# Six pairs of gate units per layer as Strassen products of 2x2 blocks, with the weights there in four slots

## The chip, the cores and the metric

The kernel runs on one core of one Trainium2 chip. The metric is the time of one execution in device microseconds, as the median of several runs.

## The reference, cut to what matters

Two layers are computed for 512 prompt rows and 64 sample rows, which the kernel carries together as 576 tokens. One layer of the reference:

```python
proj = x @ w_in + b_in        # columns: q_a k_a v_a g_a q_b k_b v_b g_b q_idx k_idx w_idx r_a r_b
y_a = stick_breaking(q_a, k_a, v_a, ...) * silu(g_a)
y_b = sparse_attention(q_b, k_b, v_b, q_i, w_i, k_i, ...) * silu(g_b)
merged = sigmoid(r_a) * (y_a @ w_pa) + sigmoid(r_b) * (y_b @ w_pb)
x = layer_norm(ALPHA * x + merged @ w_out, ln_g, ln_b)
```

`x` has 1024 features, and `r_a` and `r_b` (the merge gates) have 1024 columns each. The change concerns the products `x @ w_in` for the last 768 columns of `r_a` and of `r_b`.

## The kernel before

Every dense product is split in three: the weight `w` is held as `w_hi` (a rounded copy) and `w_lo` (the rest), and `x` as `xT_hi` and `xT_lo`, both feature-major (8 blocks of 128 features by 576 tokens). TensorE (PE) forms hi\*hi, hi\*lo and lo\*hi. The work is cut in units of 128 output columns, listed in `UNITS`. One unit is two halves of 288 tokens, eight feature blocks each, three products each: 48 matmuls of 128x128 by 128x288 (`product`, L551, L559).

The end of each layer, called the tail here, is RA0, RA1, RB0, RB1, PR0, PR1 and then three times the same for the next pair: RA2, RA3, RB2, RB3, PR2, PR3 and so on to PR7. RA and RB are the gate units of `r_a` and `r_b`; PR is the product of the gated attention outputs `late_y_hi`/`late_y_lo` with `w_proj_a` and `w_proj_b`, two groups (i=0 and 1) of 24 matmuls. After the tail comes w_out (L915), eight units in two halves of four, whose first half writes columns 0 to 511 of five token tiles. Then each tile gets its residual and its norm, and layer 1 begins.

For each unit there are these steps, each on the queue of one engine, which executes in order:

- SyncE (SP) loads a chunk of two units (1 MB) into one of two `raw` slots, when POOL is through with the units that were in it (`weights`, L440).
- ScalarE (ACT) rounds the unit into `w_hi` (`head`, L966), which has two slots. It waits for the unit two before to be done on PE.
- GpSimd (POOL) writes `w_lo = raw - w_hi` (`rest`, L1760 and L1761, two instructions of 512 elements per partition).
- PE multiplies (`dense`, L563). Before each group it calls `wait_evacuated` (L542), which waits until the group two before has been read out of PSUM.
- For RA and RB, ACT evacuates the group through a sigmoid into `qy` (`evacuate`, L1074). For PR, VectorE (DVE) multiplies the gates in `qy` by PSUM (L1720, once per group, counted by `s_mul`), adds the two products (L1723), ACT rounds the sum into `late_m_hi` (L1320), and POOL forms `late_m_lo` (L1887).

`wait_evacuated` for the first group of PR1 reads, with `u` the unit of the group two before (PR0):

```python
if UNITS[u][0] == "PR":
    pe.wait_ge(s_mul, L * 16 + 2 * UNITS[u][1] + g - 2 - GROUP[u] + 1)
```

That is the first multiplication of PR0 on DVE. At the start of the tail DVE multiplies the attention outputs by their gates (L1692, `s_gate`), and computes the last two low parts of y (L1695), which wait for the ACT copies that stand behind the sigmoid of RB0. The queue of ACT there is: sigmoid of RA0, head of RB0, two copies of y; sigmoid of RA1, head of RB1, two copies; sigmoid of RB0, head of PR0, two copies; sigmoid of RB1, head of PR1.

In layer 0 DVE also scales and shifts the kept `x` (`scale_and_shift_x`, L1704 and L1708, ten instructions) between PR5 and PR6, on data that SP brings back from DRAM behind the weights of the third PR chunk (L474).

## Time and profile before

| | us |
|---|---|
| median of three runs | 1036.26 |
| lowest and highest | 1035.33, 1036.78 |
| the profiled execution | 1037.99 |
| its span, first to last instruction | 1036.0 |

The profiled execution is 1.99 us longer than its span and 1.73 us longer than the median. Its mean granted TensorE clock is 0.995. Busy times are sums of instruction lengths; matmuls are pipelined, so the length of one (about 0.30 us at 288 columns) is more than the distance between two. Distances are read from the starts in the timeline or from the length and the count of a stretch in the chain.

### The profile page before, as it was taken

The page shows a single profiled execution, that of the slowest core. Times are in us where ns is not written, and L with a number is a line of the kernel's source. Part 1 is how long each engine was busy: PE and PEld are TensorE (multiplying, and loading weights), DVE is VectorE, ACT ScalarE, POOL GpSimd, SP SyncE. Part 2 cuts the span into 40 slices and gives each one's busy share as a digit, 9 for nine tenths or more (in the row PEclk, how much of TensorE's full clock was granted, in tenths as well). Part 3 has the DMA queues.
Part 4 walks back from the last instruction along what each step waited for, and adds up shares of the span by engine and source line. Part 5 has one row for each costly group of instructions (what it writes and reads, how often), then busy time and mean ns, then how long its engine had stood idle before and what let it go on. Part 6 is the DMA issues. An engine that isn't in the chain of part 4 may idle for free.

```text
span 1036.0 us, 18876 instructions
## 1 busy us (share of the span) xinstructions
PE 1006.2 (97%) x7590; PEld 923.9 (89%) x7590; DVE 616.7 (60%) x1221; ACT 487.9 (47%) x843; POOL 520.0 (50%) x454
## 2 busy tenths in 40 slices
PE   6999999999999999999999999999999999999996
PEld 5888997888899999998888999787888999999975
DVE  7479995879963201351764899978898320110137
ACT  6564335659866322223126633466788542222220
POOL 2425455636656635556425265555465465545540
PEclk9999999999999999999999999999999999999999
DMA  7522542101121325233344134301111222342312
GB/s 233 188 61 74 170 142 87 37 7 42 52 72 41 124 83 187 79 96 116 93 167 126 42 94 127 128 2 43 42 42 42 82 82 82 113 152 82 113 50 91
DMA packets 70106, 95.45 MB, mean 92 GB/s; under 512 B 4474, under 2 KB 61284, under 8 KB 69380
## 3 DMA queue, kind: packets, MB, share of 16 engines
q1 hardware_dynamic: 66068, 82.68, 24.6%
q0 software_dynamic: 3776, 11.50, 3.3%
q8 instruction: 60, 0.98, 0.4%
q14 instruction: 26, 0.21, 0.1%
q10 hardware_dynamic: 176, 0.07, 0.0%
HBM read 79.47 MB, written 14.78 MB: 91 GB/s over the span
## 4 chain that ended last, share of the span: by engine, by line
PE 82%; DVE 13%; ACT 2%; issue 2%; DMA 0%; POOL 0%; DVEq 0%; ACTq 0%; POOLq 0%
PE ps L559 37%; PE ps L915 11%; PE ps L866 10%; PE ps L781 4%; DVE attn L1520 3%; DVE top L1517 3%; PE ps L583 3%; PE ps L760 2%; PE ps L802 2%; DVE attn L1493 2%; PE ps L841 2%; PE ps L820 2%; PE ps L742 2%; PE ps L607 1%; PE ps L729 1%
## 5 line engine op out<-in xcount | busy, mean ns | idle before, releaser
L1760 POOL TENSOR_TENSOR w_lo<-raw,w_hi 128x512 fp32r<-128x512 f32 x115 | 155.1, 1349 | 374.1 <-ACT w_hi L966 373.9
L559 PE MATMUL ps<-xT_hi,w_hi 128*128 128x288 f32 x864 | 256.9, 297 | 0.0
L559 PE MATMUL ps<-xT_hi,w_lo 128*128 128x288 f32 x864 | 255.2, 295 | 0.0
L559 PE MATMUL ps<-xT_lo,w_hi 128*128 128x288 f32 x864 | 255.1, 295 | 0.0
L966 ACT ACTIVATE w_hi<-raw 128x1024 fp32r<-128x1024 f32 (+1 forms) x116 | 121.3, 1047 | 109.9 <-PE ps L559 71.2
L559 PEld LDWEIGHTS ps<-xT_hi,w_hi 128*128 128x128 f32 x864 | 162.7, 188 | 1.6 <-issue 1.1
L559 PEld LDWEIGHTS ps<-xT_lo,w_hi 128*128 128x128 f32 x864 | 162.8, 188 | 0.0
L559 PEld LDWEIGHTS ps<-xT_hi,w_lo 128*128 128x128 f32 x864 | 162.7, 188 | 0.0
L1761 POOL TENSOR_TENSOR w_lo<-raw,w_hi 128x512 fp32r<-128x512 f32 x115 | 157.3, 1368 | 0.0
L1720 DVE TENSOR_TENSOR qy<-qy,ps 128x576 f32<-128x576 f32 x32 | 24.1, 754 | 204.0 <-PE ps L559 204.0
L1074 ACT ACTIVATE qy<-ps,bias 128x576 f32<-128x576 f32 x33 | 24.5, 742 | 126.5 <-PE ps L559 126.4
L1854 POOL TENSOR_TENSOR attn<-attn 128x1024 f32<-128x1024 f32 (+1 forms) x24 | 54.2, 2260 | 54.8 <-DVE attn L1628 54.8
L866 PE MATMUL ps<-xT_hi,w_hi 128*128 128x288 f32 x256 | 77.8, 304 | 0.0
L559 PE MATMUL ps<-late_y_hi,w_lo 128*128 128x288 f32 x256 | 75.7, 296 | 0.0
L559 PE MATMUL ps<-late_y_lo,w_hi 128*128 128x288 f32 x256 | 75.7, 296 | 0.0
L559 PE MATMUL ps<-late_y_hi,w_hi 128*128 128x288 f32 x256 | 75.6, 295 | 0.0
L866 PE MATMUL ps<-xT_lo,w_hi 128*128 128x288 f32 x256 | 75.4, 294 | 0.0
L866 PE MATMUL ps<-xT_hi,w_lo 128*128 128x288 f32 x256 | 75.3, 294 | 0.0
L1628 DVE TENSOR_TENSOR_SCAN attn<-attn 128x512 f32<-128x512 f32 (+4 forms) x72 | 70.7, 1035 | 1.9 <-ACT attn L1248 1.8
L1517 DVE MAX8 top<-attn 128x8 f32<-128x512 f32 (+3 forms) x116 | 63.6, 548 | 3.9
L1831 POOL TENSOR_TENSOR attn<-mask,bias_near 128x256 f32<-128x256 bf16 (+2 forms) x80 | 48.6, 620 | 33.8 <-DVE row_min L1538 32.1
L1520 DVE MATCH_REPLACE8 attn<-top,attn 128x512 f32<-128x512 f32 (+3 forms) x116 | 61.4, 529 | 0.0
(229 smaller groups left out, 2366.8 us busy)
## 6 DMA issues: line engine op xcount, KB each, us to landing
raw<-in_w_in SPq DMA_DIRECT2D x44, 1024.0 KB, 5.2
raw<-in_w_out SPq DMA_DIRECT2D x8, 1024.0 KB, 4.9
x_kept<-x_nat SPq DMA_DIRECT2D x2, 2560.0 KB, 11.1
x_nat<-x_kept SPq DMA_DIRECT2D x2, 2560.0 KB, 11.7
raw<-in_w_proj_a SPq DMA_DIRECT2D x8, 512.0 KB, 3.5
raw<-in_w_proj_b SPq DMA_DIRECT2D x8, 512.0 KB, 4.6
x_nat<-in_x_prompt SPq DMA_DIRECT2D x4, 512.0 KB, 5.3
out<-stage POOLq DMA_DIRECT2D x8, 256.0 KB, 4.9
```

Of the source, the lines that this page charges most:

```text
L559: last = mm(out, a, b[:, HALF * half:HALF * (half + 1)], start=(k == 0 and i == 0), stop=(k == n - 1 and i == 2))
L781: last = mm(ps[:, 7, 0:HALF], a[:, k, :], b[:, k, cols], start=(k == 0 and i == 0), stop=(k == 7 and i == 2))
L866: last = mm(ps[:, 4 + n % 2, 0:HALF], a[:, k, :], b[:, k, cols], start=(k == 0 and i == 0), stop=(k == 7 and i == 2))
L915: last = mm(ps[0:nt, bank, :], a[:, 2 * q + k, t0:t0 + nt], b[:, k, :], start=(first and k == 0 and i == 0), stop=(last_k and k == 1 and i ...
L966: act_f(hi, src, ACT.Copy).then_inc(s_hi, 1)
L1517: v.max(top8[0:n, r % 2, :], acc).then_inc(s_top, 1)
L1520: v.match_replace(acc, top8[0:n, r % 2, :], acc, TAKEN).then_inc(s_top, 1)
L1628: last = v.tensor_tensor_scan(log, log, from_last(past_clamp[:, at:at + n]), 0.0, ALU.add, ALU.add)
L1760: g.tensor_tensor(lo[:, 0:half, :], src[:, 0:half, :], hi[:, 0:half, :].bitcast(f32), ALU.subtract)
L1761: g.tensor_tensor(lo[:, half:, :], src[:, half:, :], hi[:, half:, :].bitcast(f32), ALU.subtract).then_inc(s_lo, 1)
L1831: g.tensor_tensor(mb[:, far:nk], mask[0:n, mk + far:mk + nk], bn, ALU.add).then_inc(s_mb, 1)
L1854: g.tensor_tensor(z, z, sp_slot[p % 3][:, 0:w], ALU.subtract).then_inc(s_lw, 1)
```

## The change

In each layer the six pairs (RA2, RA3), (RB2, RB3), ... (RB6, RB7) are computed by seven block products in place of eight. The weights of a pair are a 2x2 matrix of blocks A (two units by two halves of the features), and x is a 2x2 matrix of blocks B (two halves of the features by two halves of the tokens). A block product, called a quarter, is 4 feature blocks by three products of 288 columns: 12 matmuls. With the sums S1 = A21+A22, S2 = S1-A11, S3 = A11-A21, S4 = A12-S2 and T1 to T4 on the side of x, it is the Winograd form of Strassen's scheme.

Added to the queues:

- DVE: 14 token-sum steps per layer of 1152 elements per partition, T1 to T4 and their low parts. Six (`token_sum_early`) stand among the last gate halves of the attention stage. Eight (`token_sums_late`, seven, and `last_token_sum_lo`) stand after L1695 and ahead of the merge of PR0. Four weight sums of 512 elements per pair (`weight_sums`), and seven steps of 288 elements out of PSUM per pair (`combine`).
- ACT: four roundings of token sums per layer, seven roundings of 512 elements per pair in place of two of 1024, and three sigmoids per pair in place of two.
- POOL: seven subtractions of 512 elements per pair in place of four.

From RA2 on, the two slots of `w_hi`/`w_lo` are four slots of 512 columns, through to the first half of w_out. The products of PR0 and PR1 go to PSUM banks 0 to 7, but `wait_evacuated` is still called for them. `bias_near` shares its memory with the weight sums and is loaded again in layer 1. The return of x from DRAM is moved from behind the third PR chunk to behind the first w_out chunk, and `scale_and_shift_x` to behind the last merge. The two parameter loads of L1880 and L1881 move with it.

The core of the diff:

```diff
+SUMS = ("A21+A22", "S1-A11", "A12-S2", "A11-A21")
+ST_LEFT = ("A11", "S2", "A12", "S1", "S4", "S3", "A22")
+ST_BANK = (0, 1, 0, 2, 3, 4, 5)
+QUARTERS = []
+for _J in range(1, 4):
+    QUARTERS += [(k, _J, i) for k in ("RA", "RB") for i in range(7)]
+    QUARTERS += [("PR", m, i) for m in (2 * _J, 2 * _J + 1) for i in range(2)]
+Q_WO = len(QUARTERS)
+QUARTERS += [("WO", q, i) for q in range(4) for i in range(2)]
...
-                sp.wait_ge(s_lo, L * NU + 1 + (FIRST_UNIT[c - 1] if c >= 2 else 0))
+                if c < 2:
+                    sp.wait_ge(s_lo, L * T0 + 1)
+                    if L:
+                        sp.wait_ge(s_wlo, L * 4)
+                elif FIRST_UNIT[c - 2] < T0:
+                    sp.wait_ge(s_lo, L * T0 + 1 + FIRST_UNIT[c - 1])
+                else:
+                    sp.wait_ge(s_qlo_w, L * NQ + quarters_through(c - 2))
...
-                    if CHUNKS[c][0:2] == ("PR", 2):
+                    if CHUNKS[c][0:2] == ("WO", 0):
+                        sp.wait_ge(s_qdone, L * N_USED + QAT[("PR", 6, 0)])
...
                             pe.wait_ge(s_ylo, L * 6 + 6)
                             pe.wait_ge(s_ylo_v, L * 2 + 2)
                             mv = [(late_y_hi[:, 4 * i + k, :], late_y_lo[:, 4 * i + k, :]) for k in range(4)]
-                            product(GROUP[u] + i, st[4 * i:4 * i + 4], mv, 128)
+                            product(GROUP[u] + i, st[4 * i:4 * i + 4], mv, 128, 4 * m + 2 * i)
...
+                def quarter_product(Q, out, moving, go_on=False):
+
+                    pe.wait_ge(s_qlo_w, L * NQ + Q + 1)
+                    _, hi, lo = quarter_views(Q)
+                    bh, bl = moving
+                    for k in range(4):
+                        for i, (a, b) in enumerate(((hi, bh), (hi, bl), (lo, bh))):
+                            last = mm(out, a[:, k, :], b[:, k, :], start=(k == 0 and i == 0 and not go_on),
+                                      stop=(k == 3 and i == 2), skip_group_check=True)
+                    return last
...
+                def pair_products(kind, J):
+
+                    for i in range(7):
+                        if i == 2:
+                            pe.wait_ge(s_st, L * 7 * N_PAIR + 7 * pair_of(kind, J) + 1)
+                        else:
+                            bank_free(kind, J, ST_BANK[i])
+                        if J == 1 and kind == "RA" and i == 1:
+                            pe.wait_ge(s_tf, L * 14 + 11)
+                        if J == 1 and kind == "RA" and i == 6:
+                            pe.wait_ge(s_tf, L * 14 + 14)
+                        quarter_product(QAT[(kind, J, i)], ps[:, tail_bank(kind, J, ST_BANK[i]), 0:HALF], ST_RIGHT[i],
+                                        i == 2).then_inc(s_qdone, 1)
...
+                        act.wait_ge(s_qdone, L * N_USED + Q - 3)
+                    src, hi, _ = quarter_views(Q)
+                    act_f(hi, src, ACT.Copy).then_inc(s_qhi_w, 1)
...
+                    if n == 1:
+                        act.wait_ge(s_gate, L * 8 + 8)
+                        token_sum_hi(t1_hi[:, :, :], t1[:, :, :], 3)
+                        token_sum_hi(t3_hi[:, :, :], t3, 6)
+                    if n == 2:
+                        token_sum_hi(t2_hi[:, :, :], t24, 8)
+                evacuate(T0 - 3)
+                head(T0 - 1)
+                act.wait_ge(s_grp, L * NG + groups_through(T0 - 3))
+                token_sum_hi(xT_hi[:, 0:4, HALF:TOK], t24, 13)
+                for m in range(2):
+                    quarter_head(2 * m)
+                    quarter_head(2 * m + 1)
+                    merged_hi(m)
...
+                def token_sum_step(n, out, in0, in1, op):
+
+                    dve.wait_ge(s_tf, L * 14 + n)
+                    v.tensor_tensor(out, in0, in1, op).then_inc(s_tf, 1)
...
+                def token_sums_late():
+
+                    token_sum_step(6, t24, b22[0], t1[:, :, :], ALU.subtract)
+                    token_sum_step(7, t24, t24, b22[1], ALU.add)
+                    dve.wait_ge(s_th, L * 4 + 1)
+                    token_sum_step(8, t1_lo[:, :, :], t1[:, :, :], t1_hi[:, :, :].bitcast(f32), ALU.subtract)
+                    dve.wait_ge(s_th, L * 4 + 2)
+                    token_sum_step(9, t3_lo[:, :, :], t3, t3_hi[:, :, :].bitcast(f32), ALU.subtract)
+                    dve.wait_ge(s_th, L * 4 + 3)
+                    token_sum_step(10, t2_lo[:, :, :], t24, t2_hi[:, :, :].bitcast(f32), ALU.subtract)
+                    token_sum_step(11, t24, b21[0], t24, ALU.subtract)
+                    token_sum_step(12, t24, t24, b21[1], ALU.add)
+
+                def last_token_sum_lo():
+
+                    dve.wait_ge(s_th, L * 4 + 4)
+                    token_sum_step(13, t4_lo[:, :, :], t24, b12[0], ALU.subtract)
...
+                        v.tensor_tensor(s1, a21, a22, ALU.add).then_inc(s_wsum, 1)
+                        dve.wait_ge(s_wsum, done + 1)
+                        v.tensor_tensor(s2, s1, a11, ALU.subtract).then_inc(s_wsum, 1)
+                    if 1 in steps:
+                        if P:
+                            dve.wait_ge(s_qlo_w, L * NQ + quarter_of_pair(P - 1) + 6)
+                        dve.wait_ge(s_wsum, done + 2)
+                        v.tensor_tensor(s4, a12, s2, ALU.subtract).then_inc(s_wsum, 1)
+                        v.tensor_tensor(s3, a11, a21, ALU.subtract).then_inc(s_wsum, 1)
...
+                        dve.wait_ge(s_qdone, q0 + 1)
+                        v.tensor_copy(acc, bank(0)).then_inc(s_st, 1)
+                        dve.wait_ge(s_qdone, q0 + 2)
+                        dve.wait_ge(s_st, at + 1)
+                        v.tensor_tensor(acc, acc, bank(1), ALU.add).then_inc(s_st, 1)
...
+                token_sums_late()
+                weight_sums("RA", 1, (0, 1))
+                last_token_sum_lo()
+                merge(0)
+                merge(1)
+                for J in range(1, 4):
+                    combine("RA", J, (0,))
+                    weight_sums("RB", J, (0,))
+                    combine("RA", J, (1,))
+                    weight_sums("RB", J, (1,))
+                    combine("RA", J, (2,))
+                    combine("RB", J, (0, 1, 2))
+                    merge(2 * J)
+                    if J < 3:
+                        weight_sums("RA", J + 1, (0, 1))
+                    merge(2 * J + 1)
+                if L == 0:
+                    scale_and_shift_x()
 
                 dve.wait_ge(s_back, L * 16 + 16)
...
+                rest(T0 - 1)
+                for m in range(2):
+                    quarter_rest(2 * m)
+                    quarter_rest(2 * m + 1)
+                    merged_rest(m)
+                for J in range(1, 4):
+                    q = QAT[("RA", J, 0)]
+                    for Q in range(q + 4, q + 18):
+                        quarter_rest(Q)
```

## Rows read from the trace of the kernel before

**Rows 1.** Page, part 1: busy time, share of the span and instructions of each engine.

```profile
PE 1006.2 (97%) x7590; PEld 923.9 (89%) x7590; DVE 616.7 (60%) x1221; ACT 487.9 (47%) x843; POOL 520.0 (50%) x454
```

**Rows 2.** Critical chain in order of time: start, length (us), what; layer 0 (layer 1 alike).

```profile
318.50 153.36 PE ps L559 x1152
```

**Rows 3.** Windows over that stretch: each engine's busy us and count, granted clock, DMA.

```profile
core 0: us, PE busy (x) PEld busy (x) DVE busy (x) ACT busy (x) POOL busy (x), PEclk, DMA share, GB/s
318.50:471.90 153.40, 153.40 (x1153) 153.20 (x1154) 48.04 (x45) 51.13 (x66) 87.31 (x63) 1.00 0.33 107
819.40:972.80 153.40, 153.40 (x1155) 153.21 (x1154) 28.88 (x34) 51.16 (x65) 81.76 (x61) 1.00 0.31 100
```

**Rows 4.** Waits, PE: engine, line, releaser: total us, times, longest.

```profile
PE ps L490 <- DMA attn<-in_ln_in_b: 6.3, 1, 6.3
```

**Rows 5.** Timeline, PE, layer 0: first matmuls of units PR0 and PR1.

```profile
344.20 0.30 PE L559 MATMUL ps<-late_y_hi,w_hi 128*128 128x288 f32 x1
...
350.60 0.29 PE L559 MATMUL ps<-late_y_hi,w_hi 128*128 128x288 f32 x1
```

**Rows 6.** Timeline, DVE, layer 0: start, length, line, tiles, shape, count, idle before.

```profile
340.33 3.15 DVE L1695 TENSOR_TENSOR late_y_lo<-qy,late_y_hi 128x576 fp32r<-128x576 f32 x2 [11.42 <-ACT late_y_hi L415]
347.67 0.76 DVE L1720 TENSOR_TENSOR qy<-qy,ps 128x576 f32<-128x576 f32 x1 [4.19 <-PE ps L559]
350.80 0.75 DVE L1720 TENSOR_TENSOR qy<-qy,ps 128x576 f32<-128x576 f32 x1 [2.38 <-PE ps L559]
351.58 0.76 DVE L1723 TENSOR_TENSOR qy<-qy 128x576 f32<-128x576 f32 x1
```

**Rows 7.** Timeline, ACT, layer 0, around the third and fourth gate unit.

```profile
338.04 0.74 ACT L1074 ACTIVATE qy<-ps,bias 128x576 f32<-128x576 f32 x1 [3.76 <-PE ps L559]
344.40 0.74 ACT L1074 ACTIVATE qy<-ps,bias 128x576 f32<-128x576 f32 x1 [3.53 <-PE ps L559]
345.04 1.04 ACT L966 ACTIVATE w_hi<-raw 128x1024 fp32r<-128x1024 f32 x1
```

**Rows 8.** One line's DVE instructions, min/median/max ns: two SBUF operands, 576 and 1024.

```profile
L1692 DVE TENSOR_TENSOR qy<-qy,x_nat x8: 745/746/1984, 320.6 to 328.2; 128x576 f32<-128x576 f32 x8
L1708 DVE TENSOR_TENSOR x_nat<-x_nat,attn x5: 1210/1214/2320, 446.4 to 453.2; 128x1024 f32<-128x1024 f32 x5
L1704 DVE TENSOR_TENSOR x_nat<-x_nat,stage x5: 2303/2306/2445, 435.1 to 444.2; 128x1024 f32<-128x1024 f32 x5
```

**Rows 9.** Timeline, POOL, layer 0: alone first, then beside the DVE lines above.

```profile
346.17 1.27 POOL L1760 TENSOR_TENSOR w_lo<-raw,w_hi 128x512 fp32r<-128x512 f32 x1 [2.25 <-ACT w_hi L966]
...
354.72 1.42 POOL L1887 TENSOR_TENSOR late_m_lo<-qy,late_m_hi 128x576 fp32r<-128x576 f32 x1
...
436.33 2.27 POOL L1761 TENSOR_TENSOR w_lo<-raw,w_hi 128x512 fp32r<-128x512 f32 x1
438.56 2.40 POOL L1887 TENSOR_TENSOR late_m_lo<-qy,late_m_hi 128x576 fp32r<-128x576 f32 x1
```

**Rows 10.** Lines by form, 318 to 472 us, ACT: two lengths of a copy.

```profile
L966 ACT ACTIVATE w_hi<-raw 128x1024 fp32r<-128x1024 f32 x25 | 26.3, 1054 | 37.8 <-PE ps L559 35.6 <-PE ps L866 2.2
L1320 ACT ACTIVATE late_m_hi<-qy 128x576 fp32r<-128x576 f32 x7 | 4.8, 687 | 3.4 <-DVE qy L1723 3.4
```

**Rows 11.** Windows: PE's granted clock after the matmuls of 101.2 to 103.9 us.

```profile
104.45:107.50 3.05, 3.05 (x14) 3.05 (x14) 2.91 (x7) 0.71 (x2) 3.05 (x3) 0.50 0.04 8
```

**Rows 12.** Timeline, DVE, layer 0: first and last of the gate halves that end the attention stage.

```profile
303.91 0.52 DVE L1643 TENSOR_SCALAR x_nat<-ps,bias 128x288 f32<-128x288 f32 x1 [2.03 <-PE ps L866]
...
317.46 0.52 DVE L1643 TENSOR_SCALAR x_nat<-ps,bias 128x288 f32<-128x288 f32 x1 [4.62 <-PE ps L866]
```

**Rows 13.** DMA issues: tiles, queue, count, KB each, median us to landing.

```profile
raw<-in_w_in SPq DMA_DIRECT2D x44, 1024.0 KB, 5.2
x_nat<-x_kept SPq DMA_DIRECT2D x2, 2560.0 KB, 11.7
```

**Rows 14.** Timeline, DVE, layer 0: the first residual after w_out.

```profile
494.35 0.69 DVE L1733 SCALAR_TENSOR_TENSOR x_nat<-x_nat,ps 128x512 f32<-128x512 f32 x1 [20.91 <-PE ps L915]
```

More of the change, by code:

```diff
@@ L544, in wait_evacuated @@
                     if g >= 2:
[L545 removed]
+                        u = max(n for n in range(T0) if GROUP[n] <= g - 2)
                         if UNITS[u][0] == "PR":
@@ new lines, in merge_products @@
+                def merge_products(m):
+                    for i in range(2):
+                        for half in range(2):
+                            cols = slice(HALF * half, HALF * half + HALF)
+                            bank_free("PR", m, 2 * i + half)
+                            last = quarter_product(QAT[("PR", m, i)], ps[:, tail_bank("PR", m, 2 * i + half), 0:HALF],
+                                                   (late_y_hi[:, 4 * i:4 * i + 4, cols], late_y_lo[:, 4 * i:4 * i + 4, cols]))
+                        last.then_inc(s_qdone, 1)
@@ new lines, in token_sum_early @@
+                def token_sum_early(n):
+                    if n == 0:
+                        dve.wait_ge(s_ki_st, L * 32 + 32)
+                        dve.wait_ge(s_kv_st, L * 64 + 64)
+                        token_sum_step(0, t1[:, :, :], b12[0], b11[0], ALU.subtract)
+                    elif n == 1:
+                        token_sum_step(1, t1[:, :, :], t1[:, :, :], b12[1], ALU.add)
+                    elif n == 2:
+                        token_sum_step(2, t1[:, :, :], t1[:, :, :], b11[1], ALU.subtract)
+                    elif n == 3:
+                        for slot in range(2):
+                            dve.wait_ge(s_ka_st[slot], L * 64 + 64)
+                        token_sum_step(3, t3, b22[0], b12[0], ALU.subtract)
+                    elif n == 4:
+                        token_sum_step(4, t3, t3, b22[1], ALU.add)
+                    elif n == 5:
+                        token_sum_step(5, t3, t3, b12[1], ALU.subtract)
@@ L1709, in scale_and_shift_x, with merge @@
                     dve.wait_ge(s_x_in, 10)
-                for m in range(8):
-                    if L == 0 and m == 6:
-                        scale_and_shift_x()
+                def merge(m):
                     u = U[("PR", m)]
```

292 lines of the change are left out of this document (237 added, 55 removed).

## The prediction

> **What bounds the kernel now.** First the page's part 1: PE is busy 97% of the span, the other engines about half [rows 1]. Then the chain of work that ended last: in each layer one piece covers the whole tail, 1152 matmuls in 153.36 us with nothing between them [rows 2], which is 133.1 ns per matmul. The windows over both tails show PE busy for all of 153.4 us at a granted clock of 1.00 (2.4 GHz), DVE for 48 and 29 us, ACT for 51, POOL for 87 and 82 [rows 3]. The list of waits names no line of the tail (its longest entry is one of 6.3 us at the start of the span) [rows 4]. So in the tail a matmul removed is worth 133 ns, and each new wait of PE costs its whole length.
>
> **Matmuls removed.** A pair was 2 x 48 = 96 matmuls and becomes 7 x 12 = 84. Twelve pairs in two layers: 144 x 133.1 ns = 19.2 us, 9.6 us per layer. One quarter takes PE 12 x 0.133 = 1.60 us, a PR group 3.19 us. PR0 ran into PR1 with a distance of 6.40 us for 48 matmuls and a satisfied wait between [rows 5], so I give the extra satisfied waits between quarters nothing; the bound above is in the rivals.
>
> **The wait before PR1.** Its first group waits for the first multiplication of PR0 on DVE. Before, that multiplication started at 347.67, in the middle of PR0, and PR1 started at 350.60 without waiting [rows 5, 6]. In the changed program the same multiplication stands behind all late sums in DVE's queue. In the times of layer 0 of before:
>
> - L1695 ends as before at 340.33 + 3.15 = 343.48 [rows 6], as it waits for ACT behind RB0's sigmoid, which waits for PE [rows 7].
> - The length of a DVE operation with two SBUF operands is 0.745 us for 576 elements and 1.210 for 1024 [rows 8], hence 1.04 ns per element: 1.34 us for 1152 and 0.68 for 512. A dependent one starts 0.03 us after the end (350.80 + 0.75 to 351.58) [rows 6].
> - Seven token-sum steps, each dependent: 7 x 1.37 = 9.6. Four weight sums: 2.8. The eighth token step: 1.4. The multiplication: 0.75. Together 14.5 us; alone they would end at 358.0.
> - POOL runs beside them. Where DVE's L1704 ran beside POOL, its instructions took 2.30 us, though the same shape and kind of operands took 1.21 in L1708, and POOL's L1761 and L1887 took 2.27 and 2.40 against 1.27 (L1760, same shape) and 1.42 [rows 8, 9]. 1.21 and 1.27 together are 2.48: the two take turns, with about 0.2 us of overlap. So each POOL instruction that falls in costs DVE about 1.1 us. Four fall in: two for the unit PR1 (its head moves from 345.04 to about 348, behind T2's rounding), and the first two quarters, since their heads stand behind T4's rounding on ACT, at about 356, and the merge is still to come. 4 x 1.1 = 4.5: the multiplication ends at 362.5.
>
> PR1 starts at 362.6 and not at 350.6: 12.0 us of wait per layer. Its bounds: with no turn-taking 7.5, with none of the overlap and a fifth POOL instruction inside 13.5. ACT's queue adds one smaller wait within this time, no further cost: RB1's sigmoid (before at 344.40 [rows 7]) stands behind T2's rounding, which needs the second late step (346.2). Sigmoid and rounding end at about 348.2, and PR0's second group, due at 347.4, waits 0.8 us.
>
> For this the Trainium skill, page "SBUF — State Buffer", section "Who interferes with whom", states a rule against the change: VectorE and GpSimd share one port pair under an exclusive lock, and section "SBUF: two separate sides" adds that an operation with two SBUF inputs takes it for the whole instruction, the other blocking fully. By that rule the four instructions cost DVE their full 1.27 us each, 5.1 in place of 4.5; the trace nearly agrees (2.30 against 2.48).
>
> **The clock after that wait.** After the small matmuls of 101.2 to 103.9 the granted clock fell to 0.50 (1.2 GHz), and in 3.05 us PE started 14 matmuls of 288 columns in place of 23 [rows 11]: 14 x (0.24 - 0.133) = 1.5 us lost. No row shows a PE wait of 12 us in the middle of dense work. I take one such stretch per layer, 1.5 us, as a gap is less work than small matmuls are; bounds 0 and 3.0 (two such stretches).
>
> **The steady part of the tail.** Three times 14 quarters at 1.60 us and 4 PR groups at 3.19. POOL needs 1.27 us per quarter [rows 9] and takes turns with four weight sums: 14 x 1.27 + 4 x 0.68 = 20.5 of 22.4 us, so it keeps up on average. ACT needs 0.6 us per quarter (1.05 for 1024 elements, 0.69 for 576 [rows 10]) and three sigmoids per pair of at most 0.74 [rows 7]: 6.4 of 11.2. DVE has 4 x 0.68 + 7 x at most 0.75 = 8.0 of 11.2. Four slots allow 3 x 1.60 = 4.8 us from the release of a slot to its next use, and the round trip takes 0.2 + 0.6 + 0.1 + 1.3 = 2.2. The tight point is the fifth quarter of each RA pair. POOL must first do the low part of the merge before it: from the end of the last PR group 0.2, multiplication 0.75, sum 0.8, rounding 0.7, POOL's merge part 1.4, then the quarter 1.3, and 0.2 for signals: 5.4 us, against four quarters of PE, 6.4. Turns with that sum, with the four weight sums of the pair and with the quarters still queued add 1 to 2.5 us. I take 0.7 us of wait, three times per layer: 2.1 us (bounds 0 and 4.5).
>
> **Covered edits.** The six early token sums (8.2 us) stand in the attention stage between gate halves before which DVE idles four times, first 2.03 and last 4.62 us [rows 12]; PE needs each half's bank two halves later. Nothing is charged; if the cover is gone, up to 1 us per layer. The order of SP: x returns (11.7 us) about 12 us before w_out and the second w_out chunk (5.2 us) is queued behind it [rows 13], whose use is 14 us after the start of w_out (three units and a bit took 494.35 - 471.86 = 22.5 us [rows 2, 14]). Scaling x then takes 10 x 1.13 plus turns, 20 us at most, before the first residual, which waited 20.91 us on DVE for PE [rows 14]: nothing, or up to 1 us in layer 0. In layer 1 `bias_near` is one more load of 1 MB, long before its use: nothing. The x scaling was beside PE before (no wait in the tail), so its move gains nothing.
>
> **Sum.** Per layer -9.6 + 12.0 + 1.5 + 2.1 = +6.0; two layers +12.0. Profiled execution: span 1036.0 + 12.0 and 1.99 around it, 1050.0. The median before was 1.73 below its profiled execution: 1048.3.
>
> **Rivals.**
>
> 1. *DVE's queue without turns.* Token sums work on other tiles than L1704 did, and could be free of POOL. Then PR1 waits 358.0 - 350.6, 7.5 us with the signal, the steady part has no wait, and the clock costs 1.5: per layer -0.6, in all 1035.1. Against it: L1692, on `qy`, also went from 0.745 to 1.984 beside POOL [rows 8]. 10%. If in it the clock does not fall, 1032: within its share.
> 2. *The wait does not bind.* PE passes into PR1 as before, only the matmuls are saved: 1036.26 - 19.2 = 1017.1, or up to 1022 with small waits. For it: the tail had no PE wait at all [rows 4] and DVE idles most of it [rows 3]. Against: the wait names the multiplication, and the sums stand ahead of it in one queue. It decides for this if DVE did them before 350. 6%.
> 3. *POOL becomes the bound of the whole steady part.* If turns with DVE and signals lift a quarter on POOL from 1.27 to over 1.60 us, PE waits at each of 42 quarters. At 1.9 us that is 0.3 x 42 = 12.6 per layer less the 2.1 charged, 21 more in all: 1069. Against: only four DVE operations of two SBUF operands in 14 quarters. 7%.
> 4. *The change doesn't do what it says, in time:* a change of tile and wait every 12 matmuls slows the stream. At 0.1 us per quarter, 54 quarters and groups per layer, it costs 5.4 per layer, and 1059 in all. Against: the boundary at 350.60 costs nothing [rows 5]. 5%.
>
> **How the numbers follow.** The forecast, with its own bounds, has 72%: 1048.3, and 1039 to 1057 for most of it (a wait of 11 to 13.5 per layer, the clock 0 to 3.0, the steady part 0 to 4.5, not all at one end). The range reaches into rival 1, since that is the nearest case and one run could mix both: 1035 to 1058. Left out are rivals 2, 3, half of 4 and of 1. Within 0.2% (about what a measurement of this kernel can tell from no change) is 1034.2 to 1038.3: 8%, most of rival 1 and the low end of the forecast. Faster: rival 2, the rest of rival 1 and 3% for costs all at their low end, 12%. Slower: 80%.
>
> **What would show it.** The list of waits of PE with two of 10 to 13 us at the first PR1 matmul, released by the DVE multiplication; in DVE's timeline seven token sums from about 343.5, some of 1.34 and some of about 2.4 us, each of those beside a POOL row; a granted clock of 0.50 in a window behind each wait; small waits of PE on `w_lo` at the fifth quarters; 7446 matmuls. Wrong if PE starts PR1 within 8 us of the end of PR0, or if PE waits on POOL at every quarter.

## The result, and the profile of the changed kernel

| | before | after |
|---|---|---|
| median, us | 1036.3 | 1052.6 (4 runs, 1052.46 to 1056.41) |
| ratio | 1 | 1.0167, interval 1.0143 to 1.0191 |
| profiled execution, us | 1037.99 | 1056.41, the longest of the four |
| its span, us | 1036.0 | 1054.5 (the other three: 1050.5 to 1050.7) |

The kernel became 1.7% slower, 16.3 us. Forecast were 1048.3 us and slower. The page's part 1 of the changed kernel, as [rows 1] for before:

```profile
PE 995.6 (94%) x7446; PEld 909.8 (86%) x7446; DVE 765.7 (73%) x1381; ACT 528.9 (50%) x943; POOL 588.4 (56%) x490
```

PE has 144 matmuls fewer and 10.6 us less of busy time, DVE 149 us more and POOL 68 us more. PE was 97% busy and is 94% busy. The list of PE's waits says where it stands (engine, line, releaser: total us, times, longest):

```profile
PE ps L663 <- issue: 21.1, 2, 10.6
PE ps L594 <- DMA attn<-in_ln_in_b: 6.4, 1, 6.4
...
PE ps L1039 <- POOL w_lo L2239: 2.6, 6, 0.5
...
PE ps L970 <- POOL w_lo L2119: 2.3, 2, 1.2
```

The list gives no releaser for the first ("issue": the engine waited for nothing that the profile shows); e1_bank_wait below shows what it waits for. Of these four lines the list of before has the second alone, the one of [rows 4]. The windows over the two tails and over the wait in layer 0, and behind it (each engine's busy us and count, granted clock, share of DMA):

```profile
320.88:480.74 159.86, 147.10 (x1082) 145.48 (x1082) 92.37 (x109) 71.30 (x113) 115.53 (x82) 0.97 0.31 100
830.33:991.32 160.99, 148.22 (x1082) 146.62 (x1082) 92.34 (x109) 71.31 (x113) 114.47 (x80) 0.96 0.29 95
356.00:364.80 8.80, 0.00 (x0) 0.00 (x0) 8.70 (x9) 2.20 (x3) 2.99 (x2) 0.62 0.38 119
364.90:366.20 1.30, 1.30 (x5) 1.30 (x6) 1.27 (x2) 0.00 (x0) 0.00 (x0) 0.50 0.00 0
```

A tail was 153.4 us [rows 3] and is 159.9 and 161.0. In the wait PE does nothing and DVE is busy all the time; behind it the granted clock is 0.50. DVE's queue from the end of the low parts of y to the merge of PR0, layer 0 (start, length, line, tiles, shape, count, idle time before):

```profile
343.21 3.14 DVE L2031 TENSOR_TENSOR late_y_lo<-qy,late_y_hi 128x576 fp32r<-128x576 f32 x2 [11.39 <-ACT late_y_hi L509]
346.27 1.35 DVE L1888 TENSOR_TENSOR x_nat<-xT_hi,t 128x1152 f32<-128x1152 f32 x1
...
352.03 2.32 DVE L1888 TENSOR_TENSOR t_lo<-x_nat,t_hi 128x1152 fp32r<-128x1152 f32 x1
354.39 2.30 DVE L1888 TENSOR_TENSOR x_nat<-xT_hi,x_nat 128x1152 f32<-128x1152 f32 x1
356.72 1.36 DVE L1888 TENSOR_TENSOR x_nat<-x_nat,xT_lo 128x1152 f32<-128x1152 f32 x1
...
359.44 0.69 DVE L1945 TENSOR_TENSOR w_sums<-raw,w_sums 128x512 f32<-128x512 f32 x1
360.05 1.75 DVE L1946 TENSOR_TENSOR w_sums<-raw 128x512 f32<-128x512 f32 x1
361.73 2.41 DVE L1888 TENSOR_TENSOR t_lo<-x_nat,xT_hi 128x1152 fp32r<-128x1152 f32 x1
364.06 1.41 DVE L2059 TENSOR_TENSOR qy<-qy,ps 128x576 f32<-128x576 f32 x2
```

and POOL and PE at the same time:

```profile
351.86 1.28 POOL L2118 TENSOR_TENSOR w_lo<-raw,w_hi 128x512 fp32r<-128x512 f32 x1 [6.13 <-ACT w_hi L1130]
353.10 2.38 POOL L2119 TENSOR_TENSOR w_lo<-raw,w_hi 128x512 fp32r<-128x512 f32 x1
359.94 1.32 POOL L2239 TENSOR_TENSOR w_lo<-raw,w_hi 128x512 fp32r<-128x512 f32 x1 [4.46 <-ACT w_hi L1486]
361.22 1.70 POOL L2239 TENSOR_TENSOR w_lo<-w_sums,w_hi 128x512 fp32r<-128x512 f32 x1
```

```profile
364.90 0.58 PE L663 MATMUL ps<-late_y_hi,w_hi 128*128 128x288 f32 x1 [10.55 <-issue]
```

Token sums of 1.36 us become 2.3 to 2.4 and a weight sum of 0.69 becomes 1.75 in exactly four places, each beside one of the four POOL instructions. PE starts PR1 at 364.90, where it started at 350.60 [rows 5].

### The profile page after: what moved, and what is told of

It reads as the page before. It is cut to its first block, busy times and chain, and to the rows that moved or that the text cites. A ratio compares the mean times of both kernels' runs of the same rounds, so it can differ in the third digit from the quotient of the medians.

```text
span 1054.5 us, 19080 instructions
## 1 busy us (share of the span) xinstructions
PE 995.6 (94%) x7446; PEld 909.8 (86%) x7446; DVE 765.7 (73%) x1381; ACT 528.9 (50%) x943; POOL 588.4 (56%) x490
## 4 chain that ended last, share of the span: by engine, by line
PE 67%; DVE 16%; POOL 8%; issue 5%; ACT 3%; DMA 0%; DVEq 0%; ACTq 0%; POOLq 0%
PE ps L1039 14%; PE ps L663 11%; PE ps L1081 10%; PE ps L970 7%; PE ps L885 4%; DVE attn L1751 3%; POOL w_lo L2239 3%; DVE top L1748 3%; PE ps L687 3%; PE ps L864 2%; PE ps L906 2%; DVE attn L1724 2%; PE ps L945 2%; PE ps L924 2%; PE ps L846 2%
## 5 line engine op out<-in xcount | busy, mean ns | idle before, releaser
L663 PE MATMUL ps<-xT_hi,w_hi 128*128 128x288 f32 x480 | 143.8, 300 | 0.9 <-POOL w_lo L2119 0.9
L663 PE MATMUL ps<-xT_hi,w_lo 128*128 128x288 f32 x480 | 142.1, 296 | 0.0
L663 PE MATMUL ps<-xT_lo,w_hi 128*128 128x288 f32 x480 | 142.1, 296 | 0.0
L663 PEld LDWEIGHTS ps<-xT_hi,w_hi 128*128 128x128 f32 x480 | 90.8, 189 | 2.6 <-POOL w_lo L2119 1.4
L663 PEld LDWEIGHTS ps<-xT_hi,w_lo 128*128 128x128 f32 x480 | 90.7, 189 | 0.0
L663 PEld LDWEIGHTS ps<-xT_lo,w_hi 128*128 128x128 f32 x480 | 90.7, 189 | 0.0
L2239 POOL TENSOR_TENSOR w_lo<-w_sums,w_hi 128x512 fp32r<-128x512 f32 x48 | 75.3, 1585 | 19.1 <-ACT w_hi L1486 19.1
L1130 ACT ACTIVATE w_hi<-raw 128x1024 fp32r<-128x1024 f32 (+1 forms) x72 | 74.9, 1042 | 20.3 <-PE ps L711 10.0
L1486 ACT ACTIVATE w_hi<-raw 128x512 fp32r<-128x512 f32 x76 | 47.8, 629 | 74.3 <-PE ps L1039 46.5
L970 PE MATMUL ps<-xT_hi,w_hi 128*128 128x288 f32 x256 | 78.0, 305 | 2.3 <-POOL w_lo L2119 2.3
L970 PE MATMUL ps<-xT_lo,w_hi 128*128 128x288 f32 x256 | 75.4, 294 | 0.0
L970 PE MATMUL ps<-xT_hi,w_lo 128*128 128x288 f32 x256 | 75.3, 294 | 0.0
L1859 DVE TENSOR_TENSOR_SCAN attn<-attn 128x512 f32<-128x512 f32 (+4 forms) x72 | 68.5, 1003 | 1.8 <-ACT attn L1412 1.8
L1384 ACT ACTIVATE attn<-attn,row_min 128x512 f32<-128x512 f32 (+4 forms) x80 | 44.6, 557 | 35.8 <-DVE row_min L1769 35.7
```

Source lines behind the costliest of these rows:

```text
L663: last = mm(out, a, b[:, HALF * half:HALF * (half + 1)], start=(k == 0 and i == 0), stop=(k == n - 1 and i == 2))
L970: last = mm(ps[:, 4 + n % 2, 0:HALF], a[:, k, :], b[:, k, cols], start=(k == 0 and i == 0), stop=(k == 7 and i == 2))
L1130: act_f(hi, src, ACT.Copy).then_inc(s_hi if u < T0 else s_whi, 1)
L1859: last = v.tensor_tensor_scan(log, log, from_last(past_clamp[:, at:at + n]), 0.0, ALU.add, ALU.add)
L2239: g.tensor_tensor(lo, src, hi.bitcast(f32), ALU.subtract).then_inc(s_qlo_w, 1)
```

## The experiments

The ranges are those of all runs of a kernel; ratios are to the kernel before, run on the same chip (median 1036.1 to 1037.1).

**e1_bank_wait: PR1 without a wait for banks.** PR0 and PR1 have banks of their own in the changed kernel, so the wait is not needed for PR1.

```diff
-                            wait_evacuated(GROUP[u] + i)
+                            if m == 0:
+                                wait_evacuated(GROUP[u] + i)
```

> PE no longer calls the wait for the group two before at PR1, whose products go to banks 4 to 7 that nobody has used since the attention stage. All work stays. If the 10.6 us wait is the wait for DVE's first multiplication, PR1 starts when its low part is there, about 355.6 in layer 0 of the changed kernel's times and not 364.9. Then RA2 needs bank 0 and so the same multiplication at 364.8, and its third quarter the copy behind both merges, at about 370: it reaches that point some 6.5 us earlier per layer than in the changed kernel, clock included. That gives about 1039 us (1036 to 1042). If the wait were for something else (the low part of PR1, the attention outputs), nothing would change: 1052.6.

Measured: 1043.5 us (1043.46 to 1043.65), ratio 1.0067 [1.0052, 1.0082]: 9.1 us less than the changed kernel. The line of 21.1 us is gone. What stands in its place (L2060 is the first multiplication of PR0, L2240 POOL's low part of a quarter):

```profile
PE ps L1040 <- DVE qy L2060: 5.4, 2, 2.7
PE ps L1040 <- POOL w_lo L2240: 4.1, 7, 0.9
```

The first Strassen products ask for the same DVE queue one unit later: the wait is for DVE's work, and the bank wait was only the first place where PE met it. The time is 1.5 us above the expected range. PE also waits more for low parts than in the changed kernel: 4.1 us for those of quarters, where that had 2.6, and 3.3 us for those of units, where it had 0.9.

**e2_sums_first: the late token sums ahead of the low parts of y.** DVE idles there for 11.39 us (its row above).

```diff
+                dve.wait_ge(s_gate, L * 8 + 8)
+                token_sums_late()
                 for n, i in enumerate(Y_ORDER[6:]):
                     dve.wait_ge(s_yhi, L * 8 + 7 + n)
...
-                token_sums_late()
                 weight_sums("RA", 1, (0, 1))
```

> The seven late token sums are moved on DVE ahead of the two low parts of y, into the 11.4 us in which DVE idles after the gating, and the rounding of T2 on ACT one step up; all work stays. Theory A, only the order of DVE's queue matters: the sums fit into that idle time, PR1 starts on time, the wait of 11 us and the low clock behind it go, some 1025 us. Theory B, DVE and POOL take turns on two-operand work: in that time POOL has 10 instructions for RB0, RB1, PR0 and y, so PE waits for low parts there (about 1.4 us before RB0, 4.5 before RB1, 2 before PR0) in place of before PR1: about 1041 us, with waits of PE on POOL w_lo in the three units.

Measured: 1040.2 us (1039.39 to 1042.72), ratio 1.0041 [1.0023, 1.0059]. PE now passes from PR0 into PR1 without a wait. Its waits for low parts of units (five, 9.8 us in all, the longest ahead of RB1), and DVE and POOL in what was DVE's idle time:

```profile
PE ps L663 <- POOL w_lo L2119: 9.8, 5, 3.2
```

```profile
339.06 2.24 DVE L1887 TENSOR_TENSOR t_lo<-x_nat,t_hi 128x1152 fp32r<-128x1152 f32 x1
...
343.67 2.46 DVE L1887 TENSOR_TENSOR x_nat<-x_nat,xT_lo 128x1152 f32<-128x1152 f32 x1
...
337.70 2.38 POOL L2118 TENSOR_TENSOR w_lo<-raw,w_hi 128x512 fp32r<-128x512 f32 x1
340.04 2.38 POOL L2119 TENSOR_TENSOR w_lo<-raw,w_hi 128x512 fp32r<-128x512 f32 x1
342.38 5.04 POOL L2226 TENSOR_TENSOR late_y_lo<-qy,late_y_hi 128x576 fp32r<-128x576 f32 x2
```

DVE's idle time was not free: POOL worked in it. Where the two meet, the instructions of both now mostly take 2.2 to 2.6 us each, POOL's low parts are late, and PE waits for them. 12.4 us were won, and 1040.2 is still above before. Theory B and its 1041 held.

**e4_pool_extra: four more POOL instructions beside the token sums.** Ahead of the low part of unit PR1 POOL does four subtractions of 512 elements whose result is overwritten later.

```diff
+                pool.wait_ge(s_gate, L * 8 + 8)
+                for n in range(4):
+                    pool.wait_ge(s_extra, L * 4 + n)
+                    g.tensor_tensor(late_m_lo[:, 7, 0:512], xT_lo[:, 7, 0:512].bitcast(f32), xT_lo[:, 6, 0:512].bitcast(f32), ALU.subtract).then_inc(s_extra, 1)
+                pool.wait_ge(s_extra, L * 4 + 4)
                 rest(T0 - 1)
```

> POOL does four more subtractions of 512 elements per layer ahead of the low part of PR1, from SBUF into a part of late_m_lo that is overwritten later; they run beside DVE's late token sums, which there had no POOL work beside them. PE needs none of them. Turns between DVE and POOL: each adds 1.0 to 1.1 us to DVE's queue, PR1 starts 4.0 to 4.4 us later per layer, 1052.6 + 8.4 = 1061. No turns (DVE's long instructions have another cause): 1052.6 and unchanged lengths on DVE.

Measured: 1060.2 us (1059.47 to 1062.62), ratio 1.0232 [1.0212, 1.0251]: 7.6 us more than the changed kernel, 0.95 us for each of the eight added instructions. The first token sums, 1.35 us in the changed kernel, beside them:

```profile
342.30 2.44 DVE L1889 TENSOR_TENSOR x_nat<-xT_hi,t 128x1152 f32<-128x1152 f32 x1
344.77 2.33 DVE L1889 TENSOR_TENSOR x_nat<-x_nat,xT_lo 128x1152 f32<-128x1152 f32 x1
...
341.73 8.88 POOL L2251 TENSOR_TENSOR late_m_lo<-xT_lo 128x512 fp32r<-128x512 f32 x4
```

The four token sums that had stood alone are 0.88 to 1.09 us longer each. This is the price of a turn, measured by itself.

**e3_keep_warm and e8_warm100: transposes in place of the wait.** Ahead of PR1 PE does 72, then 100 transposes of the identity into a bank that is free.

```diff
                 for u in range(N_G + A_UNITS, T0):
+                    if u == T0 - 1:
+                        for n in range(72):
+                            nc.tensor.transpose(ps[:, 7, 128 * (n % 4):128 * (n % 4) + 128], ident, ident)
                     dense(u)
```

> 72 transposes of 128x128 into bank 7, whose result nobody reads, stand on PE between PR0 and PR1; at 0.127 us each they fill some 9 of the 10.6 us of waiting. Nothing else changes. If the slower matmuls of PR1 (8.2 and 9.3 us for 48, against 6.4) come from the clock that fell in the wait, PR1 takes 6.4 us again in both layers and the time falls by 3 to 4.7 us, to about 1049. If they come from anything else (the data, the banks, DVE reading PSUM), PR1 keeps its 8 to 9 us and the time its 1052.6. The start of PR1 stays at 364.9.

Measured: 1052.4 us (1050.42 to 1055.22), ratio 1.0154 [1.0132, 1.0177]: no difference from the changed kernel that these runs can tell, where about 1049 were expected. The transposes (109 ns each) ended 2.7 us before DVE was done, and in layer 0 the clock fell all the same. The windows over transposes and PR1 there:

```profile
353.50:361.30 7.80, 5.47 (x51) 5.23 (x48) 7.73 (x7) 2.21 (x3) 3.00 (x2) 1.00 0.42 134
361.70:365.00 3.30, 3.30 (x14) 3.30 (x15) 1.31 (x2) 0.68 (x1) 1.16 (x1) 0.50 0.00 0
```

PR1, by the ends of its matmuls as the trace models them, took 8.17 us in layer 0 (changed kernel: 8.18) and 6.65 in layer 1 (9.30). In layer 1 the gap was 2.7 us too and the clock stayed at 1.00. So the question was half answered, and the next kernel filled the whole wait.

> e3_keep_warm with 100 transposes of 128 x 128 in place of 72 ahead of PR1: at 109 ns each 10.9 us, as long as PE's wait there, so that no gap is left before PR1 (e3_keep_warm left 2.7 us, and the clock still fell in layer 0). The output stays the same. If the low clock behind the wait costs what the changed kernel's PR1 showed (1.8 us in layer 0, 2.9 in layer 1): 1048 (1046.5 to 1049.5), with PR1's 48 matmuls in 6.4 us in both layers. If the clock falls whatever PE did in the wait: 1052.5 to 1053, with PR1 at 8 us or more.

Measured: 1049.5 us (1048.60 to 1052.36), ratio 1.0129 [1.0111, 1.0148], its profiled span 1047.4 against 1050.5 to 1050.7 of three executions of the changed kernel: 3 us, where 4.7 had been expected. PR1 follows the last transpose and keeps its clock:

```profile
352.74 9.44 PE L1011 MATMUL ps<-ident 128*128 128x128 f32 x85
361.94 0.38 PE L663 MATMUL ps<-late_y_hi,w_hi 128*128 128x288 f32 x1
...
361.94:368.40 6.46, 6.46 (x51) 6.46 (x50) 2.00 (x3) 0.69 (x1) 1.43 (x1) 1.00 0.00 0
```

The low clock behind the wait is a cost of its own, about 1.5 us per layer by the medians, and the wait itself stays. Part of the miss is the count: by the distances of starts PR1 in the profiled execution of the changed kernel lost 1.6 and 2.7 us (8.00 and 9.13 us for 6.40), and not 1.8 and 2.9. Compared trace by trace, the two tails are 1.4 and 2.6 us shorter here. Why the medians differ by less, 3.1 us, is open: layer 1 lost 2.5 and 2.7 us in the traces of e4_pool_extra and e6_pool_order too, 1.7 in that of e12_sums_as_copies.

**e5_defer: the fourth token sum behind the merge, too.** e1_bank_wait, and in addition the two sums and the rounding moved behind `merge(0)`, the low part behind `merge(1)`. The diff shows DVE's part.

```diff
                 weight_sums("RA", 1, (0, 1))
-                last_token_sum_lo()
                 merge(0)
+                fourth_token_sum()
                 merge(1)
+                last_token_sum_lo()
```

> Both changes are about DVE's queue between the gates and the second Strassen product. As in e1_bank_wait only PR0 waits for its banks, and the fourth token sum (three of the eight steps: two sums, and the subtraction of its rounding) leaves the place ahead of PR0's merge: its two sums stand behind merge(0), its low part behind merge(1), its rounding on ACT behind the first two quarters and the merge. PE needs it only at RA1's seventh product. e1_bank_wait took 1043.5 us with 5.4 us of wait on DVE's copy and 4.1 on POOL's quarters behind PR1. Theory (the sums ahead of the merge are what PE waits for, with their turns): 2.7 us of sums and one turn fewer stand before the merge in each layer, the two waits shrink to 2 to 4 us in all: 1038 (1035 to 1041). Rival (POOL's quarters are late whatever DVE does first, since the turns only move): 1043.

Measured: 1042.9 us (1041.8 to 1044.68), ratio 1.0062 [1.0049, 1.0076]. The same time as e1_bank_wait; the theory's 1038 was wrong, though not as its rival had it:

```profile
PE ps L1040 <- DVE qy L1971: 9.0, 2, 4.5
```

L1971 is the copy of the first block product out of PSUM, and PE needs its bank for the third product. In either order it stands behind all the token sums and both merges: it starts 48.3 us behind the start of the tail in e1_bank_wait and 48.5 here. I had asked when PE needs the sum, and not what stands behind it in DVE's queue.

**e6_pool_order: POOL's second merge three quarters later.** In the steady part the changed kernel waits for POOL once per group of units:

```profile
380.12 0.37 PE L1039 MATMUL ps<-xT_hi,w_hi 128*128 128x288 f32 x1 [0.53 <-POOL w_lo L2239]
...
415.89 0.37 PE L1039 MATMUL ps<-xT_hi,w_hi 128*128 128x288 f32 x1 [0.38 <-POOL w_lo L2239]
```

The third, at 451.67, is 0.38 us again. The edit moves POOL's part of the merge from ahead of the fifth quarter of the pair to behind the seventh (`q + 6`); the expectation's "first" and "third" are counted from the fifth.

```diff
                     for Q in range(q + 4, q + 18):
                         quarter_rest(Q)
+                        if Q == q + 6:
+                            merged_rest(2 * J - 1)
...
                         quarter_rest(q + 5)
-                        merged_rest(m)
+                        if m % 2 == 0 or m == 7:
+                            merged_rest(m)
```

> The changed kernel with one edit: POOL's part of the second merge of each group (m = 1, 3, 5) stands behind the third quarter of the next pair, and no longer ahead of its first. The changed kernel lost 2.4 us per layer in the steady part of the tail, which I put at the first quarters of each RA pair, where POOL must do the merge first. Theory: these waits go, 2.0 to 2.4 us per layer, 1048.2 (1047 to 1049.5). Rival (the merge was not what made these quarters late, but turns with DVE's weight sums and the merge's own multiplications): 1052.5, with as many microseconds of wait on w_lo as before.

Measured: 1054.3 us (1053.17 to 1056.39), ratio 1.0173 [1.0155, 1.0191]. No gain. In layer 0 the first wait now stands 12.6 us behind the start of the RA pair and not 7.2, in front of the quarter that POOL does behind the merge, and the six are longer in sum:

```profile
PE ps L1039 <- POOL w_lo L2239: 4.0, 6, 1.1
```

The theory's 1048.2 was wrong, and the rival's equal waits are not what came either: they grew. POOL has so little to spare in this stretch that the merge came out as a wait at both of the places tried.

**e7_both: e5_defer and e6_pool_order together.**

> e5_defer and e6_pool_order together: the fourth token sum behind the merge, PR1 without a wait for its banks, and POOL's second merge behind the third quarter of the next pair. If the two costs are separate, e5_defer's time less 4 to 4.8 us: 1033.5 (1030 to 1037), under the kernel before for the first time. If POOL is short of time in all of the stretch behind PR1 (turns with DVE), the waits only move to the next quarter: within 1.5 us of e5_defer.

Measured: 1043.7 us (1042.12 to 1044.62), ratio 1.0065 [1.0050, 1.0080]: within 1 us of e5_defer, as its second case had it. Both single edits had failed to gain, so this run adds little.

**e12_sums_as_copies: weight sums with one operand.** For the steady part: do the turns make POOL late, or its own load?

```diff
-                        v.tensor_tensor(s1, a21, a22, ALU.add).then_inc(s_wsum, 1)
+                        (v.tensor_tensor(s1, a21, a22, ALU.add) if P == 0 else v.tensor_copy(s1, a21)).then_inc(s_wsum, 1)
```

and the other three alike.

> The changed kernel, but DVE's weight sums of all pairs except the first are copies of one of their two blocks (20 instructions per layer with one SBUF operand in place of two), so their values, and the output, are wrong; all waits and signals stay. It measures the steady part, where the changed kernel waits on POOL once per group of units, at the fifth quarter of each RA pair, 2.3 us per layer. Theory: these waits come from turns of DVE and POOL (the two sums ahead of that quarter take 1.83 and 1.66 us in place of 0.69); copies with one operand run beside POOL, the waits go, 1052.5 - 4.4 = 1048.1 (1047 to 1049.5). Rival: POOL is late there by its own load (the merge's part and four quarters within four quarters of PE), whatever DVE does: 1052.5, with the same six waits.

Measured: 1050.9 us (1049.64 to 1052.03), ratio 1.0136 [1.0114, 1.0158], 1.7 us below the changed kernel. That lies between the theory and the rival. Of the three waits per layer only the first is left (0.25 us). But the copies don't run beside POOL either (the first row is a copy while POOL is idle, the other two are beside it):

```profile
402.65 0.43 DVE L1945 COPY w_sums<-raw 128x512 f32<-128x512 f32 x1
...
410.14 1.66 DVE L1938 COPY w_sums<-raw 128x512 f32<-128x512 f32 x1
411.83 1.40 DVE L1940 COPY w_sums<-w_sums 128x512 f32<-128x512 f32 x1
```

A copy is 0.42 to 0.43 us alone and mostly 1.4 to 1.7 beside POOL. The turns are only shorter than with sums, and with them most of the waits went: DVE's sums are a cause of them. That POOL's own load is the other is argued, from what is left and from e6_pool_order. The test as I meant it, without turns, was not made.

**e9_later_start: two groups of units as dense products, then Strassen.** By now four kernels (e1, e2, e5, e6) had moved a wait or work and found a wait at the next place. Common to them is that DVE and POOL together have too much to do between the gates and RA2. So not the order is changed here but the time that there is for it. The units of J = 1 stay dense; the token sums are spread over their 38 us.

```diff
-T0 = U[("RA", 2)]
+J0 = 2
+T0 = U[("RA", 2 * J0)]
...
-                        if n >= 10:
-                            token_sum_early(n - 10)
+                        if n >= 13:
+                            token_sum_early(n - 13)
...
-                token_sums_late()
-                weight_sums("RA", 1, (0, 1))
-                last_token_sum_lo()
-                merge(0)
-                merge(1)
+                token_sum_early(3)
+                token_sum_early(4)
+                merge(0)
+                token_sum_early(5)
+                token_sum_6()
+                merge(1)
+                token_sums_late()
+                last_token_sum_lo()
+                weight_sums("RA", J0, (0, 1))
+                merge(2)
+                merge(3)
```

ACT's roundings and POOL's low parts follow the same order, and the loops over pairs run from J0.

> The Strassen products start one group of units later: RA2, RA3, RB2, RB3, PR2 and PR3 stay dense products of 1024 columns as before the change, and four pairs per layer, not six, are Strassen products (output the same). So 24 matmuls fewer per pair for 4 x 2 pairs: 96 x 133.1 ns = 12.8 us saved. The eleven token-sum steps that stood between the gates and the second Strassen product now lie in the 38 us of the group of J = 1: two ahead of merge(0), two ahead of merge(1), the others behind it; only the first three steps stay beside the gate halves. PR0 and PR1 share their banks as before the change, PR2 has the other four. Theory (the time of the changed kernel is lost because DVE and POOL together had too little time for the sums before the pair that needs them, each 512-column POOL operation beside a sum costing 1 us more): with three times the time no wait is left before PR1 nor before PR3, no low clock behind one, and of the steady part two waits of 0.7 us per layer: 1036.2 - 12.8 + 2.8 + up to 1 for the attention stage = 1026.7 (1025 to 1030), faster than both. Rival (any token sum among dense units delays POOL's low parts, so PE waits wherever they are put): 14 steps at about 1 us of turns each for POOL, up to 10 us of waits on w_lo in all: 1034 to 1038.

Measured: 1029.3 us (1028.46 to 1031.82), ratio 0.9938 [0.9921, 0.9955]: faster than both kernels, 7 us (0.6%) below before and 23 below the change, and inside the expected range. Page part 1, and two token sums beside the dense units:

```profile
PE 992.8 (97%) x7494; PEld 908.6 (89%) x7494; DVE 737.7 (72%) x1337; ACT 519.0 (51%) x915; POOL 573.5 (56%) x478
```

```profile
349.39 2.45 DVE L1899 TENSOR_TENSOR stage<-stage,xT_lo 128x1152 f32<-128x1152 f32 x1
351.88 2.35 DVE L1899 TENSOR_TENSOR x_nat<-xT_hi,t 128x1152 f32<-128x1152 f32 x1
354.14 1.41 DVE L2073 TENSOR_TENSOR qy<-qy,ps 128x576 f32<-128x576 f32 x2
```

The turns are as long as ever, but ahead of the first pair only two waits per layer reach PE: 0.75 us (the multiplication at 354.14 was needed at once) and 0.45 us for the low part of RB0. In the steady part two are left per layer, 0.53 and 0.38 us. From w_out of layer 0 to the tail of layer 1 PE takes 347.6 us as in before (347.7), where the changed kernel takes 349.7. The kernel differs from the changed one in two things at once, a longer stretch for the sums and fewer pairs; what each gives alone was not tried.

**e10_one_behind: one of those two sums behind `merge(1)`.**

```diff
-                token_sum_6()
                 merge(1)
+                token_sum_6()
```

> e9_later_start with one token sum moved: the first step of T2 stands behind merge(1) and no longer ahead of it (output the same). In e9_later_start (1029.33 us) PE waited 0.75 us per layer for merge(1)'s multiplication, ahead of which DVE had two token sums of 2.45 and 2.35 us beside POOL. If that wait is only their length, it goes, 0.9 us per layer: 1027.5 (1026.9 to 1028.3). If it is PE's arrival that is early (the sums are no cause), or another wait takes its place at once: 1029.3.

Measured: 1030.7 us (1029.22 to 1034.13), ratio 0.9947 [0.9929, 0.9965]. Not faster than e9_later_start. The wait of 0.75 us is gone and one of 1.1 us on `w_lo` has come ahead of RB2: the sums behind the moved one come later, and POOL's low part of RB2 beside them takes 2.27 and 2.38 us in place of 1.44 and 2.41:

```profile
PE ps L666 <- POOL w_lo L2139: 3.2, 4, 1.1
```

## Why the prediction held, step by step

- *Matmuls removed, -9.6 per layer.* 7590 to 7446 matmuls. In the steady part the matmuls keep their distance of 133 ns, and nearly all of the boundaries between quarters cost nothing that can be read (together at most 0.1 us per layer); four next to a wait cost 0.09 to 0.18 us each. So rival 4 fell.
- *The wait before PR1, +12.0.* PR1's start moved by 14.30 us in layer 0, of which 2.38 are the later start of the tail: 11.9, and 11.9 in layer 1. By the distances of starts 10.9 of it stand in front of PR1 (10.6 in the list, which leaves out the slower start of the first matmuls), 0.5 in PR0, where 0.8 was forecast, and 0.5, not forecast, in front of RB0 on `w_lo`. Its parts held as well: no turn on the first four sums, then four turns of 0.96, 0.94, 1.06 and 1.05 us (forecast 1.1 each), with POOL's rows beside them. Rival 1 (no turns) is refuted by these rows and by e4_pool_extra: 0.95 us for each POOL instruction added. Rival 2 fell with the wait. The upper bound of 13.5 was added up short: five full POOL instructions on top of 358.0 give 13.8 with the signal. Nothing rests on it.
- *The clock, +1.5, bounds 0 and 3.0.* 1.6 us in layer 0 and 2.7 in layer 1 of the profiled execution (8.00 and 9.13 us from the start of PR1 to that of RA2, for 6.40). By the medians e8_warm100 gives 3 us for both layers, 1.5 each. That it is the idle time of PE that does it was argued in the prediction, and is shown by this pair of kernels.
- *The steady part, +2.1, bounds 0 and 4.5.* 2.5 and 2.5 us by the distances of starts: 2.0 in three places per layer, each in front of the fifth quarter of an RA pair, as forecast (1.3 in the list of waits, which leaves out that the first matmuls behind a wait start more slowly), and most of the rest at the four boundaries named above. The reason was given a bit too narrowly: I named the merge part ahead of that quarter. e6_pool_order moved it and the wait only moved along; e12_sums_as_copies shows DVE's weight sums as one of the causes. POOL's load with its turns over several quarters explains both; its share was not measured alone. Rival 3 (POOL late at all 42 quarters) fell.
- *The attention stage, 0, or up to 1 if the cover is gone.* Here the step failed: PE starts a gate half 1.3 us late in each layer, behind a wait of 1.2 us for a low part of POOL. Rows of the changed kernel, the last two of the kernel before:

```profile
298.44 3.37 DVE L1888 TENSOR_TENSOR t<-xT_hi 128x1152 f32<-128x1152 f32 x1
304.77 2.92 DVE L1888 TENSOR_TENSOR t<-t,xT_lo 128x1152 f32<-128x1152 f32 x1
...
304.52 1.96 POOL L2212 TENSOR_TENSOR attn<-attn 128x832 f32<-128x832 f32 x1 [3.92 <-DVE attn L1859]
306.43 2.41 POOL L2118 TENSOR_TENSOR w_lo<-raw,w_hi 128x512 fp32r<-128x512 f32 x1
308.80 2.39 POOL L2119 TENSOR_TENSOR w_lo<-raw,w_hi 128x512 fp32r<-128x512 f32 x1
...
311.24 0.40 PE L970 MATMUL ps<-xT_hi,w_hi 128*128 128x288 f32 x1 [1.16 <-POOL w_lo L2119]
...
301.55 1.99 POOL L1854 TENSOR_TENSOR attn<-attn 128x832 f32<-128x832 f32 x1 [1.93 <-DVE attn L1628]
303.50 1.28 POOL L1760 TENSOR_TENSOR w_lo<-raw,w_hi 128x512 fp32r<-128x512 f32 x1
```

  Two things make POOL late. The turns lengthen the two low parts from 1.28 us to 2.4, the mechanism that I did count in the queue before PR1. And the first token sum does not stand in idle time of DVE at all: [rows 12] begin after it, and the scans of attention (L1859) now queue behind its 3.37 us, so that POOL's own attention step, which waits for them, idles 3.92 us and not 1.93. e9_later_start, which leaves only three of the six sums there, all of them later, has no such wait.
- *The sum.* +6.0 per layer were forecast. In the profiled execution layer 0 shows +11.9 + 1.6 + 2.5 + 1.4 - 9.6 = 7.8, layer 1 +11.9 + 2.7 + 2.5 + 2.0 - 9.6 = 9.5, and the start 0.95, where the granted clock was 0.50 for 6.8 us and not 3.4: 18.3 of the 18.5 us between the two spans. Of layer 1's 2.0 us, 1.3 are the wait above; 0.6 arise earlier, at the products of `ki_hi` and `q_hi`, and their cause is open. So the profiled execution is 6.5 us above the forecast of 12.0: 2.7 for the wait in the attention stage, 1.3 for the clock, 0.8 for the steady part, and the rest the start and layer 1's 0.6. The median's difference is 16.3, 4.3 above the forecast; the other three executions have no trace that would divide it. The order of SP and the return of `x` cost nothing, as charged: from the first matmul of w_out to the last takes 57.7 us in layer 0 of both kernels.
- The Trainium skill's rule of the exclusive lock ("SBUF — State Buffer", section "Who interferes with whom") was weighed against the row of before, where both instructions together took 2.30 us. The runs agree that one engine waits for the other, though not for the full length: a POOL instruction of 1.27 us costs DVE 0.88 to 1.09, so 0.2 to 0.4 us of the two overlap. The same section counts copies among the instructions of VectorE that can hold the shared pair. e12_sums_as_copies agrees (0.43 us alone, 1.40 and more beside POOL), and my expectation there, that an instruction with one operand runs free, was against it.

## What to carry to other kernels

Fewer matmuls are paid for with additions on other engines, so set what they free on PE against the time of DVE and POOL together in the stretch before the first product that needs them, as one resource wherever both read SBUF; idle time of DVE is room only where POOL is idle too. When each reordering only moves the wait, try to give the work a longer stretch, even at the price of some of the gain: here a later start with four pairs in place of six turned +16 us into -7. And ask of each instruction that is moved in a queue not only who needs it, but what now stands behind it.

## What the runs showed of the hardware

- A turn between DVE and POOL cost DVE 0.94 to 1.06 us in the changed kernel and 0.88 to 1.09 in e4_pool_extra, for a POOL instruction of 1.27, on different tiles of SBUF; with both queues full, instructions of 1.36 and 1.27 us both took 2.2 to 2.5 (e2_sums_first).
- A DVE instruction with one operand in SBUF and one in PSUM kept its length beside POOL: the multiplication of the merge took 0.75 us at 406.60 in e12_sums_as_copies, beside a subtraction of POOL at 405.94 that took its usual 1.30.
- A plain fp32 copy on DVE from SBUF to SBUF takes part in the turns: 512 elements took 0.42 to 0.43 us alone and mostly 1.40 to 1.66 beside POOL (e12_sums_as_copies; one of the four of each pair, started late in a POOL instruction, took 0.57).
- PE's granted clock went to 0.50 (1.2 GHz) after 7.9 us of transposes at 1.00 and a gap of 2.7 us in layer 0 (e3_keep_warm), but not in layer 1 of the same execution, behind the same gap. Behind gaps of 2.7 us it was 0.50 in both layers of e1_bank_wait. With no gap (e8_warm100) it stayed at 1.00 in both. What decides it at such a gap is open.
- A matmul of 288 columns is started every 0.24 us at that level and every 0.133 us at the full one.
